# Routing of a mixture-of-experts block: order of the norm, the table steps, the low parts and the zeroing

**Profile.** The page is one execution under the profiler, slowest core; times in us unless marked ns, Lnnn a source line. Parts: engine busy times, 40 slices in busy tenths (PEclk is TensorE's granted clock), DMA queues, the critical chain, the costliest instruction groups (busy, mean ns, idle before and its releaser), DMA issues.

```text
span 1720.5 us, 20850 instructions
## 1 busy us (share of the span) xinstructions
PE 1642.6 (95%) x7944; PEld 1351.0 (79%) x7945; DVE 1310.1 (76%) x1234; ACT 945.0 (55%) x924; POOL 93.1 (5%) x102
## 2 busy tenths in 40 slices
PE   3999999999989999997999999999999999999996
PEld 3877887788878878876887888888788888878884
DVE  7998586888668655767888989888898988855545
ACT  2344554433343445544777767677776767734342
POOL 1006020000000040100000000000000000000000
PEclk9999999999999999996999999999999999999998
DMA  8996434988338634355998989899898989945500
GB/s 329 364 345 217 143 116 188 362 311 319 119 120 336 240 135 141 130 210 211 347 369 314 372 311 368 330 349 373 309 374 310 361 338 348 374 173 183 184 25 26
DMA packets 64744, 450.38 MB, mean 262 GB/s; under 512 B 9106, under 2 KB 9106, under 8 KB 10516
## 3 DMA queue, kind: packets, MB, share of 16 engines
q1 hardware_dynamic: 63956, 449.27, 69.0%
q0 software_dynamic: 704, 0.05, 0.0%
HBM read 448.24 MB, written 1.05 MB: 261 GB/s over the span
## 4 chain that ended last, share of the span: by engine, by line
PE 91%; DVE 6%; ACT 1%; issue 1%; DMA 1%; SPq 0%; POOL 0%; DVEq 0%; ACTq 0%; POOLq 0%
PE ps L827 25%; PE ps L829 25%; PE ps L828 25%; PE ps L1244 2%; PE ps L1251 2%; PE ps L938 2%; DVE w_lo L1326 1%; PE ps L1071 1%; PE ps L1073 1%; PE ps L1074 1%; PE ps L1106 1%; PE ps L870 1%; DMA X<-in_x_dram 1%; PE ps L1097 1%; DVE nat L1341 1%
## 5 line engine op out<-in xcount | busy, mean ns | idle before, releaser
L1326 DVE TENSOR_TENSOR w_lo<-raw_a,w_hi 128x2048 fp32r<-128x2048 f32 x190 | 436.5, 2303 | 157.1 <-ACT w_hi L553 153.9
L1326 DVE TENSOR_TENSOR w_lo<-raw_b,w_hi 128x2048 fp32r<-128x2048 f32 x185 | 423.3, 2291 | 84.0 <-ACT w_hi L553 81.7
L553 ACT ACTIVATE w_hi<-raw_a 128x2048 fp32r<-128x2048 f32 x190 | 362.2, 1911 | 137.0 <-DMA raw_a<-in_stream_dram 69.4
L553 ACT ACTIVATE w_hi<-raw_b 128x2048 fp32r<-128x2048 f32 x185 | 353.9, 1913 | 61.6 <-PE ps L829 61.6
L827 PE MATMUL ps<-w_hi,xt_hi 128*128 128x512 f32 (+1 forms) x864 | 342.6, 397 | 6.1 <-DVE xt_lo L1364 6.1
L829 PE MATMUL ps<-w_hi,xt_lo 128*128 128x512 f32 (+1 forms) x864 | 335.1, 388 | 0.0
L828 PE MATMUL ps<-w_lo,xt_hi 128*128 128x512 f32 (+1 forms) x864 | 334.6, 387 | 0.0
L827 PE MATMUL ps<-w_hi,xg_hi 128*128 128x512 f32 x632 | 258.6, 409 | 1.5 <-DVE xg_lo L1733 1.5
L829 PE MATMUL ps<-w_hi,xg_lo 128*128 128x512 f32 x632 | 247.4, 392 | 0.0
L828 PE MATMUL ps<-w_lo,xg_hi 128*128 128x512 f32 x632 | 246.2, 390 | 0.0
L827 PEld LDWEIGHTS ps<-w_hi,xt_hi 128*128 128x128 f32 x864 | 163.5, 189 | 40.4 <-DVE xt_lo L1364 7.4
(11 more groups left out here) (233 smaller groups left out, 1722.0 us busy)
## 6 DMA issues: line engine op xcount, KB each, us to landing
raw_b<-in_experts_dram SPq DMA_DIRECT2D x168, 1024.0 KB, 4.8
raw_a<-in_stream_dram SPq DMA_DIRECT2D x128, 1024.0 KB, 5.5
raw_a<-in_experts_dram SPq DMA_DIRECT2D x98, 1024.0 KB, 4.8
raw_b<-in_stream_dram SPq DMA_DIRECT2D x29, 1024.0 KB, 5.1
table<-in_mix_table_dram SPq DMA_DIRECT2D x2, 576.0 KB, 5.5
X<-in_x_dram SPq DMA_DIRECT2D x1, 1024.0 KB, 10.6
G<-in_post_mix_dram SPq DMA_DIRECT2D x2, 512.0 KB, 5.8
G<-in_post_ffn_dram SPq DMA_DIRECT2D x2, 512.0 KB, 6.8
```

What stands on the lines that cost most here:

```text
L553: act.activation(w_hi[:, at % SPLIT_SLOTS, :], raw(j), ACT.Copy).then_inc(hi_done, 1)
L1326: dve.tensor_tensor(w_lo[:, a, :], raw(j), w_hi[:, a, :].bitcast(F32), ALU.subtract).then_inc(lo_done, 1)
```

**Starting point.**

| what | before |
|---|---|
| time, median of 3 | 1727.65 us (1726.49 to 1731.02) |
| the profiled execution's own time | 1722.26 us |
| its span | 1720.5 us |
| mean granted TensorE clock | 0.983 |
| PE busy | 1642.6 us (95%) |
| DVE busy | 1310.1 us (76%) |
| ACT busy | 945.0 us (55%) |
| POOL busy | 93.1 us (5%) |
| share of the chain that ended last | PE 91%, DVE 6%, ACT 1%, issue 1%, DMA 1% |

**Reference program.**

```python
def moe_swiglu(h, w_router, b_router, w_exp_gate, w_exp_up, w_exp_down):
    logits = (h @ w_router).astype(jnp.float32) + b_router.astype(jnp.float32)
    top_vals, top_idx = lax.top_k(logits, TOP_K)
    top_w = jax.nn.softmax(top_vals, axis=-1)
    combine = jnp.sum(jax.nn.one_hot(top_idx, N_EXPERTS, dtype=jnp.float32) * top_w[..., None], axis=-2)
    out = jnp.zeros_like(h)
    for e in range(N_EXPERTS):
        y = swiglu(h, w_exp_gate[e], w_exp_up[e], w_exp_down[e])
        out = out + combine[..., e:e + 1].astype(h.dtype) * y
    return out

# in the layer loop
x = x + g1 * rms_norm(y, norm_post_mix[layer])
h = rms_norm(x, norm_pre_ffn[layer]) * (1.0 + sc2) + sh2
y = moe_swiglu(h, w_router[j], b_router[j], w_exp_gate[j], w_exp_up[j], w_exp_down[j])
x = x + g2 * rms_norm(y, norm_post_ffn[layer])
```

**Change tried.** Nothing of what is computed changes. For the seam ahead of the routing (`keep`), tile 0's modulation is cut into two halves with tile 1's addition between them, and the low parts of both tiles and of slab 1 move behind the pick of expert 0; ScalarE makes the high parts of both tiles after the gate's exponential. TensorE runs 26 matmuls into unused columns of a bank, turns tile 1, and only then does tile 0's logits and transposes home. The one-hots, the members, the weights and the ranks are written for both tiles and both picks by one instruction each. The zeroing of y_sum, y_one and pickT is on GpSimd, that of route ahead of the seam.

```diff
--- before.py
+++ after.py
@@ -544,6 +544,14 @@
                             pool.wait_ge(x_done, 2 * TILES)
                         clear(m)
 
+            pool.wait_ge(mod_done, 24)
+            pool.wait_ge(x_done, 2 * TILES * LAYERS - TILES)
+            pool.memset(pickT[:, :], 0.0).then_inc(y_ready, 1)
+            pool.memset(y_one, 0.0).then_inc(y_ready, 2)
+            pool.wait_ge(home_psum, 4)
+            pool.wait_ge(tr_done, 2 * TR_LAYER)
+            pool.memset(y_sum[:, :, :], 0.0).then_inc(y_added, 4)
+
 
         @block.scalar
         def _(act):
@@ -609,20 +617,24 @@
                 split(1)
                 act.wait_ge(pe_done, product + 1)
                 square(1, pair(2 * which + 1), junk[1])
-                high_parts(0)
+                if not keep:
+                    high_parts(0)
                 root(1)
-                if keep:
-                    home(0)
-                else:
+                if not keep:
                     split(2)
                 act.wait_ge(x_done, TILES * (2 * l + which) + 2)
                 square(1, X[:, 1, :], junk[1])
                 root(1)
-                if keep:
-                    table_in(ACT.Exp, 3)
+                if not keep:
+                    high_parts(1)
+                    return
+                table_in(ACT.Exp, 3)
+                home(0)
+                home(1)
+                act.wait_ge(bd_ready, 1)
+                act.activation(gate[:, :, 1], gate[:, :, 0], ACT.Exp).then_inc(e2_ready, 1)
+                high_parts(0)
                 high_parts(1)
-                if keep:
-                    home(1)
 
             def table_in(func, i):
 
@@ -770,9 +782,6 @@
                 else:
                     seam(l, 0, ATT_M[l] + 8, tr + TR_H2, lambda i: expert_split(i, M_STATIC, 0), True)
 
-            act.wait_ge(bd_ready, 1)
-            act.activation(gate[:, :, 1], gate[:, :, 0], ACT.Exp).then_inc(e2_ready, 1)
-
             def gathered_high(value):
 
                 for i in range(2):
@@ -869,6 +878,11 @@
                 for i, src in enumerate(blocks):
                     ins = pe.transpose(ps(turn_bank(step))[:, i * P:(i + 1) * P], src, ident)
                 ins.then_inc(tr_psum, 1)
+
+            def fill(n):
+
+                for _ in range(n):
+                    pe.matmul(ps(5)[:, P:2 * P], ident, ident, start=True, stop=True)
 
             def turn_tile(step0, t, src, freed=None):
 
@@ -1219,14 +1233,14 @@
                 if l == 0:
                     dense_ffn(tr)
                 else:
+                    fill(26)
+                    pe.wait_ge(xn_ready, 2 * TILES * LAYERS)
+                    turn_tile(tr + TR_H2, 1, h_nat[:, 1, :], 4 * (2 * l + 1))
                     logits_of(0)
                     home(0)
-                    pe.wait_ge(xn_ready, 2 * TILES * LAYERS)
-                    turn_tile(tr + TR_H2, 1, h_nat[:, 1, :], 4 * (2 * l + 1))
                     logits_of(1)
                     home(1)
 
-            pe.wait_ge(tr_done, 2 * TR_LAYER)
             pe.wait_ge(route_ready, 1)
             member = [route[:, t, 0, 0:EXPERTS] for t in range(TILES)]
             pe.matmul(ps(4)[:, 0:EXPERTS], earlier, member[0], start=True, stop=True)
@@ -1255,6 +1269,7 @@
             pe.wait_ge(home_done, 4)
             pe.wait_ge(pick_ready, 2)
             gather()
+            pe.wait_ge(tr_done, 2 * TR_LAYER)
 
             with pe.Fori(0, EXPERTS) as e:
                 n0 = pe.snap(e * PASS + N_STATIC)
@@ -1395,12 +1410,12 @@
                         lower(s - 1)
                 lower(end - 1)
 
-            def modulated_tile(which, step0, l, t):
-
-                for i in range(2):
+            def modulated_tile(which, step0, l, t, halves=(0, 1)):
+
+                for i in halves:
                     step = step0 + 2 * t + i
                     dve.wait_ge(tr_psum, step + 1)
-                    if t:
+                    if t and l is not None:
                         dve.wait_ge(tr_done, step - 1)
                     dst = turned_tile(l, i, t)
                     for b in range(4):
@@ -1467,13 +1482,20 @@
                 added(0)
                 split(0)
                 next_normed(0)
+                if keep:
+                    modulated_tile(mod, step0, l_of, 0, (0,))
+                    variance(1)
+                    added(1)
+                    modulated_tile(mod, step0, l_of, 0, (1,))
+                    next_normed(1)
+                    modulated_tile(mod, step0, l_of, 1)
+                    return
                 modulated_tile(mod, step0, l_of, 0)
                 low_tile(step0, l_of, 0)
                 variance(1)
                 split(1)
                 added(1)
-                if not keep:
-                    split(2)
+                split(2)
                 next_normed(1)
                 modulated_tile(mod, step0, l_of, 1)
                 low_tile(step0, l_of, 1)
@@ -1687,6 +1709,8 @@
                     dve.wait_ge(mod_done, 20)
                     seam(l, 1, 2, TR_LAYER + TR_H, xn_mix, lambda i: ahead(WIN_M[1] + i), False)
                 else:
+                    dve.memset(route[:, :, :, :], 0.0).then_inc(dve_step, 1)
+                    steps[0] += 1
                     seam(l, 0, 3, tr + TR_H2, h_nat, lambda i: expert_split(i, M_STATIC), True)
 
             for t in range(TILES):
@@ -1694,26 +1718,27 @@
                 link(dve.tensor_tensor(logits[:, t, :], ps(4 + t)[:, 0:EXPERTS], router_b[:, :], ALU.add))
                 link(dve.max(best[:, t, :], logits[:, t, :]))
                 link(dve.max_index(best_i[:, t, :], best[:, t, :], logits[:, t, :]))
-            link(dve.memset(route[:, :, :, :], 0.0))
             link(dve.tensor_copy(best_f[:, :, :], best_i[:, :, :]))
             dve.tensor_tensor(gate[:, :, 0], best[:, :, 1], best[:, :, 0], ALU.subtract).then_inc(bd_ready, 1)
-            for t in range(TILES):
-                for j in range(2):
-                    link(dve.tensor_scalar(one_hot[:, t, j, :], iota[:, 0:EXPERTS], best_f[:, t, j:j + 1], None, ALU.is_equal))
-            for t in range(TILES):
-                ins = dve.tensor_tensor(route[:, t, 0, 0:EXPERTS], one_hot[:, t, 0, :], one_hot[:, t, 1, :], ALU.add)
-                ins.then_inc(route_ready, 1) if t == TILES - 1 else link(ins)
+
+            each = [P, TILES, 2, EXPERTS]
+
+            def per_pick(v):
+
+                return v.rearrange("p t (j o) -> p t j o", o=1)[:, :, 0:2, :].to_broadcast(each)
+
+            number = iota[:, 0:EXPERTS].rearrange("p (a b e) -> p a b e", a=1, b=1).to_broadcast(each)
+            link(dve.tensor_tensor(one_hot[:, :, :, :], number, per_pick(best_f[:, :, :]), ALU.is_equal))
+            dve.tensor_tensor(route[:, :, 0, 0:EXPERTS], one_hot[:, :, 0, :], one_hot[:, :, 1, :], ALU.add).then_inc(route_ready, 1)
             dve.wait_ge(e2_ready, 1)
             link(dve.tensor_scalar(gate[:, :, 0], gate[:, :, 1], 1.0, None, ALU.add))
             link(dve.reciprocal(gate[:, :, 0], gate[:, :, 0]))
             link(dve.tensor_tensor(gate[:, :, 1], gate[:, :, 1], gate[:, :, 0], ALU.mult))
-            for t in range(TILES):
-                w = route[:, t, 2, 0:EXPERTS]
-                link(dve.tensor_scalar(w, one_hot[:, t, 0, :], gate[:, t, 0:1], None, ALU.mult))
-                link(dve.scalar_tensor_tensor(w, one_hot[:, t, 1, :], gate[:, t, 1:2], w, ALU.mult, ALU.add))
+            dve.wait_ge(route_ready, 1)
+            link(dve.tensor_tensor(one_hot[:, :, :, :], one_hot[:, :, :, :], per_pick(gate[:, :, :]), ALU.mult))
+            link(dve.tensor_tensor(route[:, :, 2, 0:EXPERTS], one_hot[:, :, 0, :], one_hot[:, :, 1, :], ALU.add))
             dve.wait_ge(rank_psum, 1)
-            for t in range(TILES):
-                link(dve.tensor_copy(route[:, t, 1, 0:EXPERTS], ps(4 + t)[:, 0:EXPERTS]))
+            link(dve.tensor_copy(route[:, :, 1, 0:EXPERTS], bank[2][:, :, 0:EXPERTS]))
             dve.tensor_copy(counts[0:1, :], ps(6)[0:1, 0:EXPERTS]).then_inc(routed, 1)
             dve.wait_ge(routed, 1)
 
@@ -1733,12 +1758,11 @@
                     dve.tensor_tensor(lo, ps(2 + i), hi.bitcast(F32), ALU.subtract).then_inc(xg_ready, 1)
 
             pick_expert(0, 0)
-            dve.wait_ge(home_psum, 4)
-            dve.memset(y_sum[:, :, :], 0.0).then_inc(y_added, 4)
+            for t in range(TILES):
+                low_tile(2 * TR_LAYER - 4, None, t)
+            gathered_low(0)
+            expert_split(1, M_STATIC)
             dve.wait_ge(y_added, 4)
-            dve.memset(y_one, 0.0).then_inc(y_ready, 1)
-            dve.memset(pickT[:, :], 0.0).then_inc(y_ready, 2)
-            gathered_low(0)
 
             for e in range(EXPERTS):
                 m0 = e * PASS + M_STATIC
```

**Outcome.**

| what | before | after |
|---|---|---|
| time, median of 14 runs each | 1725.09 us | 1720.05 us |
| lowest and highest | 1721.39 to 1731.02 | 1714.25 to 1723.4 |
| the profiled execution's own time | 1722.26 us | 1722.67 us |
| its span | 1720.5 us | 1720.9 us |
| mean granted TensorE clock | 0.983 | 0.985 |

The account below looks back on a forecast made before the run. Only shortening the 33 us chain of short dependent steps between the last mixer product and first expert product counts, as TensorE is busy behind it. Terms 1.1 + 1.2 + 1.5, about 4 us, gave 1723.8 us, range 1719.0 to 1729.0.

Parts of the forecast that it names:

- The sum of three terms, 1.1 + 1.2 + 1.5 us: Between last mixer and first expert product: tile 1's logits 1.1, batching and smaller steps 1.2, gather 1.5; about 4 us.
- this step: VectorE ahead of tile 1's norm: addition at 776.76 starts near 772.4 us, modulation at 783.11 near 778.5, 4.6 us earlier.
- tile 1's logits then end near 787.0 instead of 788.1 us: On TensorE: it doesn't follow all of VectorE's 4.6 us, as tile 0's logits and transposes come after tile 1's turn; 1.1 us.
- The fall of the clock: On TensorE after the fills: 1.1 us of idling and light work follow, so the clock falls again near 780 us.
- the batched table: Routing table: batching saves 0.8 us of the four one-hots (1.02 us) and about 0.4 us of smaller steps.
- The gather, 32 instructions in 6.66 us at half clock, may see the clock rise a little earlier, 1 to 2 us: TensorE's gather ahead of the first expert product: an earlier clock rise gains 1 to 2 us, counted as 1.5.
- The ways to slower: Strongest: fills at half clock delay tile 1's turn 3 to 5 us, slab 1's low part the expert 1 to 2; slower 0.07.
- The 52 fill instructions: TensorE ahead of tile 1's turn: 26 fills, estimated 5.7 us at full clock, fit into the wait for the norm.
- Slab 1's late low part: Moved behind the routing on VectorE: in the slower case it holds up the first expert by 1 to 2 us.
- Zeroing on GpSimd: Moved zeroing: needed only later; no size given.

**Why the prediction was right in range and direction, and wrong in two terms.**

The change reorders the routing between the last mixer product and the first expert product. It was forecast to take about 4 us off (1723.8 us, range 1719.0 to 1729.0; within 0.3% of before at a chance of 0.58, faster by more at 0.35). Measured were 1720.05 us against 1725.09 us in 14 runs each, a ratio of 0.9969 (0.9955 to 0.9983), so 5.0 us, with an interval from 2.9 to 7.8; in the traces the stretch between the two products went from 32.92 to 29.39 us, 3.53 us. The time lies in the range and the direction was right. The gain of 0.31% is just past 0.3%, with an interval on both sides of it, so it was the less likely of the two outcomes by a hair. The forecast also counted from 1727.65 us, the median of three runs; from the 1725.09 us of 14 runs its 1723.8 us is only 1.3 us off. The sum of three terms, 1.1 + 1.2 + 1.5 us, came out near the 3.53 of the trace by luck: the first was 1.33 us too small, the last 1.54 too large. Times below are counted from the end of the last mixer product.

**The main cause: VectorE does tile 1's addition and norm first.** Low parts that only the experts need stood ahead of it in VectorE's program. With VectorE's order alone put back (tile 0's and slab 1's low parts ahead of tile 1's addition), the norm came after 12.47 instead of 7.97 us, the first expert product after 35.54 instead of 29.39, and the kernel took 1726.96 us, within the noise the time of before (ratio 1.0010, 0.9995 to 1.0024). With slab 1's low part (2.29 us) alone put back, it took 1726.07 us (1.0006, 0.9991 to 1.0021). With only VectorE's and ScalarE's order changed, and the zeroing moved with it, the stretch took 30.00 us, 2.92 of the 3.53 us, and the ratio was 0.9985 (0.9970 to 0.9999). The forecast had this step: tile 1's addition 4.4 us earlier, measured 4.49, and its modulation (which follows the turn) 4.6 us earlier, measured 4.96.

**Mis-sized: "tile 1's logits then end near 787.0 instead of 788.1 us".** The forecast took 1.1 us for this and the trace shows 2.43 (16.25 us after the last product instead of 18.68). The mechanism was right: TensorE, with tile 0's logits and transposes now behind tile 1's turn, passes on only part of the 4.49 us. The fall of the clock was near too: forecast 10.6 us after the last product (780 us), seen at 10.2, though in another execution of the same TensorE program at 12.7, so that this has some luck in it. What was mis-sized is the row of steps from tile 1's turn to the end of its logits (turn, tile 0's logits, its transposes home, tile 1's logits). With the turn 4.6 us earlier than before, at 777.35 us, an end near 787.0 leaves 9.65 us for them; they took 8.22. The four durations add up to 1.09 + 2.29 + 1.95 + 3.42 = 8.75 us, and 0.53 us of that is overlap, as each of the last three starts about 0.2 us ahead of the end of the one before. Where the other 0.9 us of the forecast lay stays open. The fills matter here: without them alone the clock fell after 5.9 us, the same four steps took 10.20 us, the stretch 31.00 and the kernel 1723.25 us (0.9984, 0.9974 to 0.9993).

The page "TensorE: Matmul & The Clock Gate" of the Trainium skill, in its Part 1 on the clock gate, says that the rhythm of the monitor that sets the clock isn't tied to the start of a kernel, so that the moment of a change of clock differs between runs of one kernel. The traces agree that it differs: with the same TensorE program up to there the clock fell at 10.2 us in one execution and at 12.7 in another, and tile 1's logits ended at 16.25 or 13.90 us. The page puts the spread at 500 ns either way, for the clock's first rise; these two falls lie 2.5 us apart, and here the measurement decides.

**Right in size, by luck in its parts: the batched table.** The forecast was 0.8 us from making the four one-hots in one instruction and 0.4 us from smaller steps. From tile 1's logits to the gather the traces show 6.09 us before and 4.95 after, 1.14 us; with the table alone put back to single instructions it was 5.84 us. The one-hots did shrink from 1.02 to 0.18 us, but that was worth nearly nothing. The next step on the chain needs the gate's exponential, which ScalarE makes behind its copies of tile 1's transposes; it started 2.60 us after tile 1's logits before and 2.56 after, where VectorE now waited 1.09 us for it. The whole gain lies behind it, in the weights and the copies of the ranks, where 3.49 us became 2.39. With the exponential ahead of those copies at most some 0.4 us more could be had (an estimate: the copy of the ranks starts at 793.25 us, and TensorE has the ranks ready at 792.81).

The page "VectorE: DVE Perf Modes" of the Trainium skill, in the section on the errata of instructions that read SBUF, says that each such instruction pays a fixed extra time and not a factor. The trace agrees in that the width hardly counts: adding or comparing two tensors took 0.17 us for 16 columns and 0.18 for 32.

**Missed: "The gather, 32 instructions in 6.66 us at half clock, may see the clock rise a little earlier, 1 to 2 us".** It took 6.70 us, all but the last 0.6 us of it at half clock. Nor would an earlier rise have brought that much: the clock did rise earlier in the gather in three of the experiments' kernels, whose gather took 5.18 to 5.35 us, and the first expert product still came 7.84 to 7.87 us after the gather's start, against 8.19 with the change and 8.15 before. The term of 1.5 us measured -0.04, and no trace shows more than 0.37 us to be had there (7.82 us, the least of eight).

**The ways to slower did not come.** The 52 fill instructions took 5.97 us at full clock (5.7 were estimated) and ended 0.88 us ahead of tile 1's turn. Slab 1's late low part held nothing up: from the first expert product to the end it took 918.11 us, against 918.15 before, and 918.58 with that low part alone put back. Zeroing on GpSimd (1.80 us for y_sum) lies beside the gather; in the kernel before it lay there on VectorE (1.76 us) and was not waited for either. It wasn't tested alone.

**TensorE's new order and the fills: from 0.2 to 2.4 us, by when the clock falls.** With both put back the stretch took 29.59 instead of 29.39 us and the kernel 1722.03 us (0.9975, 0.9965 to 0.9984); the interval overlaps that of the change. But with the table in single instructions, the kernel with both took 27.58 us for the stretch and the one without 30.00, with ratios of 0.9972 and 0.9985 whose intervals overlap too (these two kernels ran on different chips). With both, the clock fell after 10.2 us in the first of these comparisons and after 12.7 in the second; one trace of each kernel can't say which is usual. The fills can't be judged apart from the order that needs them: taken out alone, they cost 1.61 us of the stretch.

What stays open is the difference between 3.53 us in the traces and 5.0 us in the medians. The interval holds both. A likely part of the answer, not shown, is that the clock fell later in other executions of the change than in the profiled one: where it fell after 12.7 us, the stretch was 5.34 us shorter than before even with the table in single instructions. The mean granted clock of whole executions points the same way: 0.984 to 0.990 with the change (1714.25 us at 0.989, 1723.4 us at 0.984), 0.977 to 0.985 before it and 0.981 to 0.984 with the fills alone taken out. Other traces differ outside the stretch too: the last mixer product ends anywhere from 768.19 to 773.40 us.

**What to carry to other kernels.**

In a chain of short steps between two dense stages, look for work in an in-order engine's program that only the next stage needs and that stands ahead of a step of the chain: here one 2.29 us step of that kind, put back alone, cost 3.44 of the 3.53 us. A step won on one engine is worth only what the next wait lets through, so follow it to the first step that no longer waits: four one-hots became one here, and the next step of the chain started no earlier. And a delay of TensorE can count twice, once as the wait and once as work that then lies behind the fall of the clock. Fills put that fall off; whether they pay must be seen over several executions, as its moment differs between them.

**What the runs showed of the hardware.**

A delay on another engine came out about twice as long at TensorE. With slab 1's low part put back ahead of tile 1's addition, the norm came 1.83 us later and the idle time of TensorE behind the fills grew from 0.88 to 2.72 us; tile 1's logits ended 3.80 us later. The idle time did not bring the fall of the clock forward by much: it came 9.7 us after the last mixer product, 10.1 with 5.39 us of idle time behind the fills, and 10.2 in the changed kernel, where TensorE was at work when it came. But the block of turn, logits and transposes began later, so that it ran at a granted clock of 0.50 in 10.19 us instead of partly at full clock in 8.22. With slab 1's low part put back TensorE was busy without a gap for those 10.19 us, with transposes and logits, and the granted clock stayed at 0.50 to the end of them.

From the start of expert 0's gather to the first expert product it took 7.82 us or more in all eight traces, and 7.84 to 7.87 in the three whose gather took only 5.18 to 5.35 us. The chain of waits of the kernel without fills shows it:

```profile
794.12 5.35 PE ps L1257 x32
799.50 0.60 ACT xg_hi L790
800.12 0.70 DVE xg_lo L1757
800.83 1.14 issue
801.96 0.49 PE ps L836
```

The operands are ready at 800.82 us and the product starts 1.14 us later, in time for which the profile shows no releaser. Between the two, TensorE's program enters the loop over the experts, reads the expert's count and branches on it. That this is what takes the time wasn't tried.
